# A weight stage used as two halves, with loads and casts at other places in their engines' order

### Which function is being tuned?

```python
proj = xn @ w_in[l]
qa, ka, va, qf, kf, vf, zf = jnp.split(proj, splits, axis=-1)
qa = rope(split_heads(qa, N_MOBA_HEADS), pos)
ka = rope(split_heads(ka, N_MOBA_HEADS), pos)
...
kmean = jnp.mean(kb.astype(jnp.float32), axis=3)
gate = jnp.einsum('bhtd,bhnd->bhtn', q.astype(jnp.float32), kmean)
...
_, top_idx = lax.top_k(gate, k_sel)
```

### What does the change do?

`stage` is treated as two halves of 128 x 1024 (512 KB). Each half has a semaphore of its own for its load, and each half cast counts by itself, so the load of a half waits only for the cast of the same half. The unchanged first loads (`INIT`) count apart. In SyncE's order the loads of the key weights stand at k = 31 (before: 32) and of the value weights at k = 33 (before: 35). In GpSimd's order both halves of a cast now stand together directly behind the step of the unit that last used the buffer: Q3 for the query weights, K7 for the key weights, V7 for the value weights. Before, the six half casts stood at k = 31, 32, 34, 35, 37 and 38.

```diff
@@ -177,10 +177,11 @@
     if MEM_A <= _p < MEM_A + 4:
         STG += [('m', 2 * (_p - MEM_A), 0), ('m', 2 * (_p - MEM_A) + 1, 0)]
     STG += [('w', _p + 2, b) for b in ((1, 0, 2) if _p else (2, 0, 1))]
-STGNO = {u: i + 3 for i, u in enumerate(STG)}
-CASTS = INIT + [u for u in STG if u[0] in 'wm']
-CASTNO = {u: i + 1 for i, u in enumerate(CASTS)}
-NCAST = len(CASTS)
+STGNO = {u: i for i, u in enumerate(STG)}
+CASTS = [u for u in STG if u[0] in 'wm']
+INITNO = {u: i + 1 for i, u in enumerate(INIT)}
+CASTNO = {u: len(INIT) + 2 * i + 2 for i, u in enumerate(CASTS)}
+NCAST = len(INIT) + 2 * len(CASTS)
 
 
 KTABS = [r for r, (kind, i) in enumerate(ROPE) if kind == 'K']
...
@@ -473,7 +475,7 @@
     def sp_init(j):
         kind, a, b = INIT[j]
         if j >= 2:
-            sp.wait_ge(s_wc, CASTNO[INIT[j - 2]])
+            sp.wait_ge(s_wc, INITNO[INIT[j - 2]])
         if j % 2 == 0:
             sp.dma_start(out=stage[:], in_=wh_d[a, b]).then_inc(s_stg, 16)
         else:
...
@@ -514,22 +516,27 @@
         else:
             sp.dma_start(out=csq2_d[i], in_=cs[r % 2][:, 0:2 * SQ]).then_inc(s_tout[r % 2], 16)
 
-    def sp_stage(u):
+    def sp_stage(u, h):
+
         k = STG.index(u)
         if k:
             pk, pi, pj = STG[k - 1]
             if pk in 'wm':
-                sp.wait_ge(s_wc, CASTNO[STG[k - 1]])
+                sp.wait_ge(s_wc, CASTNO[STG[k - 1]] - 1 + h)
             elif pk == 's':
                 sp.wait_ge(s_msq, pi + 1)
             else:
                 sp.wait_ge(s_memn, pi + 1)
-        else:
+        elif h == 0:
             sp.wait_ge(s_xn, 2 * NT)
             sp.wait_ge(s_sq, 2 * NT)
         kind, a, b = u
         src = wh_d[a, b] if kind == 'w' else (wckv_d[a] if kind == 'm' else mem_d[a])
-        sp.dma_start(out=stage[:], in_=src).then_inc(s_stg, 16)
+        sp.dma_start(out=stage[:, 1024 * h:1024 * h + 1024], in_=src[:, 1024 * h:1024 * h + 1024]).then_inc(s_half[h], 16)
+
+    def sp_stages(u):
+        sp_stage(u, 0)
+        sp_stage(u, 1)
 
     def sp_cs(p, r):
         R = RN(p, r)
...
@@ -642,13 +649,13 @@
                         if rope_end[r - 2] + 1 == k:
                             sp_cs(a, r)
                 if p == MEM_A - 1 and k in (1, 4, 8, 24):
-                    sp_stage({1: ('s', 0, 0), 4: ('s', 1, 0), 8: ('n', 0, 0), 24: ('n', 1, 0)}[k])
+                    sp_stages({1: ('s', 0, 0), 4: ('s', 1, 0), 8: ('n', 0, 0), 24: ('n', 1, 0)}[k])
                 if MEM_A <= p < MEM_A + 4 and k in (2, 8):
-                    sp_stage(('m', 2 * (p - MEM_A) + (k == 8), 0))
+                    sp_stages(('m', 2 * (p - MEM_A) + (k == 8), 0))
                 if p == 0 and k in (4, 28):
-                    sp_stage(('w', 2, {4: 0, 28: 1}[k]))
-                if p and p + 2 < NH and k in (28 if MEM_A - 1 <= p < MEM_A + 4 else 12, 32, 35):
-                    sp_stage(('w', p + 2, {32: 0, 35: 2}[k] if k >= 32 else 1))
+                    sp_stages(('w', 2, {4: 0, 28: 1}[k]))
+                if p and p + 2 < NH and k in (28 if MEM_A - 1 <= p < MEM_A + 4 else 12, 31, 33):
+                    sp_stages(('w', p + 2, {31: 0, 33: 2}[k] if k >= 31 else 1))
                 if k in (7, 15, 27):
                     sp_mix(4 * p + (7, 15, 27).index(k))
                 if k == 3 and p:
...
@@ -718,34 +725,23 @@
             dst = ((wk0, wk), (wq0, wq))[b][a][:]
         pool.tensor_copy(out=dst, in_=src[:].rearrange("p (a b) -> p a b", a=KC)).then_inc(s_wc, 1)
 
-    def pool_cast(u):
+    def pool_half(u, h):
+
         kind, a, b = u
-        pool.wait_ge(s_stg, 16 * (STGNO[u] + 1))
+        pool.wait_ge(s_half[h], 16 * (STGNO[u] + 1))
         if kind == 'w':
-            if a == 2 and b == 2:
+            if h == 0 and a == 2 and b == 2:
                 pool.wait_ge(s_unit, UDONE(0, 'K', 7))
-            else:
+            elif h == 0:
                 pool.wait_ge(s_unit, UDONE(a - 1, 'KQV'[b], (7, 3, 7)[b]))
-            pool.tensor_copy(out=(wk, wq, wvv)[b][:].rearrange("p a b -> p (a b)"), in_=stage[:]).then_inc(s_wc, 1)
-        else:
-            if a == 0:
+            dst = (wk, wq, wvv)[b]
+        else:
+            if h == 0 and a == 0:
                 pool.wait_ge(s_pv, NM * 7)
-            else:
+            elif h == 0:
                 pool.wait_ge(s_unit, UDONE(MEM_A + 1 + (a - 1) // 2, 'M', a - 1))
-            pool.tensor_copy(out=wm[:].rearrange("p a b -> p (a b)"), in_=stage[:]).then_inc(s_wc, 1)
-
-    def pool_half(u, h):
-
-        kind, a, b = u
-        if h == 0:
-            pool.wait_ge(s_stg, 16 * (STGNO[u] + 1))
-            if a == 2 and b == 2:
-                pool.wait_ge(s_unit, UDONE(0, 'K', 7))
-            else:
-                pool.wait_ge(s_unit, UDONE(a - 1, 'KQV'[b], (7, 3, 7)[b]))
-        ins = pool.tensor_copy(out=(wk, wq, wvv)[b][:].rearrange("p a b -> p (a b)")[:, 1024 * h:1024 * h + 1024], in_=stage[:, 1024 * h:1024 * h + 1024])
-        if h:
-            ins.then_inc(s_wc, 1)
+            dst = wm
+        pool.tensor_copy(out=flat(dst[:])[:, 1024 * h:1024 * h + 1024], in_=stage[:, 1024 * h:1024 * h + 1024]).then_inc(s_wc, 1)
 
     def pool_table(r):
         kind, i = ROPE[r]
...
@@ -794,6 +790,9 @@
                         pool_ropesum(a, 11)
                     if MOBA[a] and kind in 'KQ' and half:
                         pool_cos(a, ROPE.index((kind, i)))
+                    if p and a < NH - 1 and half and (kind, i) in (('Q', 3), ('K', 7), ('V', 7)):
+                        pool_half(('w', p + 2, 'KQV'.index(kind)), 0)
+                        pool_half(('w', p + 2, 'KQV'.index(kind)), 1)
                 if p == NH - 1 and k in (20, 26, 32):
                     if k == 20:
                         pool.wait_ge(s_unit, LASTU[15])
...
@@ -801,11 +800,11 @@
                 if (NM * p + k) % 6 == 0 and (NM * p + k) // 6 < 12:
                     pool_table((NM * p + k) // 6)
                 if MEM_A <= p < MEM_A + 4 and k in (6, 22):
-                    pool_cast(('m', 2 * (p - MEM_A) + (k == 22), 0))
+                    pool_half(('m', 2 * (p - MEM_A) + (k == 22), 0), 0)
+                    pool_half(('m', 2 * (p - MEM_A) + (k == 22), 0), 1)
                 if p == 0 and k in (2, 26, 32):
-                    pool_cast(('w', 2, {2: 2, 26: 0, 32: 1}[k]))
-                if p and p + 2 < NH and k in (31, 32, 34, 35, 37, 38):
-                    pool_half(('w', p + 2, (1, 0, 2)[(k - 31) // 3]), (k - 31) % 3)
+                    pool_half(('w', 2, {2: 2, 26: 0, 32: 1}[k]), 0)
+                    pool_half(('w', 2, {2: 2, 26: 0, 32: 1}[k]), 1)
 
     def pool_after():
         pool.wait_ge(s_pv, NM * 16)
```

More of the change, by code:

```diff
@@ L270, in build_program @@
     s_stg = sem("stage_in")
+    s_half = [sem("stage_half_in%d" % i) for i in range(2)]
     s_ws = [sem("ws_in%d" % i) for i in range(3)]
@@ L620, in sp_heads @@
     def sp_heads():
-        sp_stage(('w', 2, 2))
+        sp_stages(('w', 2, 2))
         rope_end = {}
@@ L719, in pool_init @@
         pool.tensor_copy(out=dst, in_=src[:].rearrange("p (a b) -> p a b", a=KC)).then_inc(s_wc, 1)
-    def pool_cast(u):
-        kind, a, b = u
-        pool.wait_ge(s_stg, 16 * (STGNO[u] + 1))
-        if kind == 'w':
-            if a == 2 and b == 2:
-                pool.wait_ge(s_unit, UDONE(0, 'K', 7))
-            else:
-                pool.wait_ge(s_unit, UDONE(a - 1, 'KQV'[b], (7, 3, 7)[b]))
-            pool.tensor_copy(out=(wk, wq, wvv)[b][:].rearrange("p a b -> p (a b)"), in_=stage[:]).then_inc(s_wc, 1)
-        else:
-            if a == 0:
-                pool.wait_ge(s_pv, NM * 7)
-            else:
-                pool.wait_ge(s_unit, UDONE(MEM_A + 1 + (a - 1) // 2, 'M', a - 1))
-            pool.tensor_copy(out=wm[:].rearrange("p a b -> p (a b)"), in_=stage[:]).then_inc(s_wc, 1)
     def pool_half(u, h):
         kind, a, b = u
-        if h == 0:
-            pool.wait_ge(s_stg, 16 * (STGNO[u] + 1))
-            if a == 2 and b == 2:
+        pool.wait_ge(s_half[h], 16 * (STGNO[u] + 1))
+        if kind == 'w':
+            if h == 0 and a == 2 and b == 2:
                 pool.wait_ge(s_unit, UDONE(0, 'K', 7))
-            else:
+            elif h == 0:
                 pool.wait_ge(s_unit, UDONE(a - 1, 'KQV'[b], (7, 3, 7)[b]))
-        ins = pool.tensor_copy(out=(wk, wq, wvv)[b][:].rearrange("p a b -> p (a b)")[:, 1024 * h:1024 * h + 1024], in_=stage[:, 1024 * h:1024 * h + 1024])
-        if h:
-            ins.then_inc(s_wc, 1)
+            dst = (wk, wq, wvv)[b]
+        else:
+            if h == 0 and a == 0:
+                pool.wait_ge(s_pv, NM * 7)
+            elif h == 0:
+                pool.wait_ge(s_unit, UDONE(MEM_A + 1 + (a - 1) // 2, 'M', a - 1))
+            dst = wm
+        pool.tensor_copy(out=flat(dst[:])[:, 1024 * h:1024 * h + 1024], in_=stage[:, 1024 * h:1024 * h + 1024]).then_inc(s_wc, 1)
     def pool_table(r):
@@ L895, in pe_w @@
         if n == 0:
-            pe.wait_ge(s_wc, CASTNO[('w', 1, 2)])
```

(9 more changed lines are left out.)

### What did one profiled run look like?

One profiled execution on the slowest core, in us unless ns is written; L12 is line 12 of the kernel. 1 busy time (PEld: TensorE's weight loads), 2 busy tenths in 40 slices (PEclk: granted clock), 3 DMA queues, 4 the chain that ended last, 5 costly groups with the idle time before them and its releaser, 6 DMA issues.

```text
span 2704.0 us, 63724 instructions; the slowest of 8 cores (2691.5 to 2704.0 us)
## 1 busy us (share of the span) xinstructions
PE 2566.8 (95%) x22838; PEld 1884.6 (70%) x22838; DVE 1537.2 (57%) x2622; ACT 1237.5 (46%) x2242; POOL 703.9 (26%) x500
## 2 busy tenths in 40 slices
PE   5998999999999999999999899899999999999996
PEld 4656767667677777777667565588888888844442
DVE  4776557777665455557777612567677767710004
ACT  4666664444455555664444444544444444421111
POOL 1022233333011101243332175811111111133223
PEclk9999999999999999999999899999999999999998
DMA  9945233434322112333442854276444444455454
GB/s 287 289 139 146 90 97 113 123 111 111 108 90 82 50 52 67 98 102 109 127 115 73 271 182 156 79 215 191 142 145 153 156 141 146 132 192 201 157 200 143
DMA packets 101492, 377.27 MB, mean 140 GB/s; under 512 B 11984, under 2 KB 32448, under 8 KB 78656
## 3 DMA queue, kind: packets, MB, share of 16 engines
q1 hardware_dynamic: 101184, 373.19, 43.3%
HBM read 346.91 MB, written 26.25 MB: 138 GB/s over the span
## 4 chain that ended last, share of the span: by engine, by line
PE 84%; DVE 6%; DMA 4%; issue 3%; ACT 1%; POOL 1%; SPq 1%; DVEq 0%; ACTq 0%; POOLq 0%
PE ps L1248 23%; PE ps L878 19%; PE ps L887 13%; PE ps L1264 10%; PE ps L1175 4%; PE ps L1055 4%; PE ps L1025 4%; DVE sb_dacc L1672 2%; DMA sb_stage<-wh 1%; PE ps L1273 1%; PE ps L1062 1%; DMA rk_d<-sb_rowt 1%; PE ps L1155 1%; PE ps L1137 1%; DVE sb_h L1885 1%
## 5 line engine op out<-in xcount | busy, mean ns | idle before, releaser
L1672 DVE TENSOR_TENSOR sb_dacc<-sb_P,sb_dacc 128x516 f32<-128x516 bf16 x576 | 475.5, 826 | 222.4 <-ACT sb_P L1345 165.3
L878 PE MATMUL ps<-sb_x,sb_wk 128*128 128x512 bf16 x1920 | 470.8, 385 | 1.4 <-DVE sb_VV L1712 0.9
L887 PE MATMUL ps<-sb_wv,sb_x 128*128 128x128 bf16 x7168 | 447.0, 219 | 3.1 <-POOL sb_wv L746 3.1
L887 PEld LDWEIGHTS ps<-sb_wv,sb_x 128*128 128x128 bf16 x7168 | 423.3, 98 | 16.5 <-issue 4.0
L878 PEld LDWEIGHTS ps<-sb_x,sb_wk 128*128 128x128 bf16 x1920 | 188.0, 99 | 181.4 <-issue 12.7
L1503 ACT ACTIVATE sb_y<-sb_t,sb_convb,sb_convw 128x512 f32<-128x512 f32 x176 | 143.4, 815 | 360.4 <-DVE sb_t L1854 360.3
L1055 PE MATMUL ps<-sb_P,sb_VV 128*128 128x258 bf16 (+1 forms) x1280 | 246.8, 275 | 31.9 <-DVE sb_P L1654 25.1
L1264 PE MATMUL ps<-sb_aT,sb_wd 128*128 128x512 bf16 x1232 | 266.1, 379 | 0.0
L1025 PE MATMUL ps<-sb_q,sb_kT 128*128 128x258 bf16 (+1 forms) x1280 | 248.6, 273 | 14.9 <-ACT sb_P L1345 11.3
L1344 ACT ACTIVATE sb_P<-ps,sb_fb,sb_rS 128x258 bf16<-128x258 f32 x320 | 181.7, 568 | 173.9 <-PE ps L1025 132.0
L1338 ACT ACTIVATE sb_P<-ps 128x516 bf16<-128x516 f32 x264 | 158.0, 600 | 167.1 <-PE ps L1025 143.4
(11 more groups left out here) (195 smaller groups left out, 3820.8 us busy)
## 6 DMA issues: line engine op xcount, KB each, us to landing
sb_ws<-wup SPq DMA_DIRECT2D x88, 1024.0 KB, 5.7
sb_stage<-wh SPq DMA_DIRECT2D x48, 1024.0 KB, 5.8
sb_ws<-wdn SPq DMA_DIRECT2D x64, 704.0 KB, 6.8
sb_xp<-xr SPq DMA_DIRECT2D x64, 512.0 KB, 9.8
sb_cs<-csk_d SPq DMA_DIRECT2D x64, 512.0 KB, 3.6
sb_ws<-wo SPq DMA_DIRECT2D x16, 1024.0 KB, 7.0
sb_m<-mask_d SPq DMA_DIRECT2D x42, 258.0 KB, 4.0
sb_cs<-csq_d SPq DMA_DIRECT2D x32, 258.0 KB, 3.0
```

What stands on the lines that cost most here:

```text
L878: ins = pe.matmul(ps[:, BANK[i], 0:n], lhsT=w[:, kc, :], rhs=src[:, kc, c0:c0 + n], start=(kc == 0), stop=(kc == KC - 1))
L887: ins = pe.matmul(ps[:, BANK[i], 128 * t:128 * t + 128], lhsT=src[:, kc, c0:c0 + 128], rhs=wvv[:, kc, :], start=(kc == 0), stop=(kc == KC ...
L1672: dve.tensor_tensor(out=dacc[:], in0=P[:], in1=dacc[:], op=ALU.add).then_inc(s_da, 1)
```

### How fast was the old version?

| what | value |
|---|---|
| kernel, median of 3 runs | 2702.36 us (2699.31 to 2703.62) |
| profiled execution, span of its slowest core | 2704.0 us |
| TensorE (PE) busy | 2566.8 us (95%) |
| VectorE (DVE) busy | 1537.2 us (57%) |
| ScalarE (ACT) busy | 1237.5 us (46%) |
| GpSimd (POOL) busy | 703.9 us (26%) |
| PE waited from 220 to 1480 us for DVE's masked P (L1654) | 20.0 us, 21 times |
| PE waited there for DVE's block sums (L1573), at the gate | 5.9 us, 8 times |
| DVE's masking of P (L1654) at 582.19 us and at 584.13 us | 0.42 us and 0.41 us |
| POOL waited for loads of `stage` ahead of its casts to wk and wv | 133.2 us, 25 times |

### What was expected?

TensorE, 95% busy and working in order, was taken to set the time over the heads. Gates +13 us, VectorE's backlog -5 us and value weights -3 us made +5 us, a little perhaps absorbed: 2706 us, range 2694 to 2717.

### Faster or slower?

About level: a run takes 0.27% more time than it did.

| | before | after |
|---|---|---|
| kernel, median | 2700.76 us | 2709.07 us |
| ratio, 95% interval | 1 | 1.0027 (1.0016 to 1.0037) |
| profiled execution, span of its slowest core | 2704.0 us | 2708.3 us |
| mean span of the 8 cores in it | 2698.6 us | 2702.6 us |
| stage of the heads, mean of the 8 cores | 1367.9 us | 1376.5 us |

The changed kernel is slower by 0.27%, 7.3 us of 2700.76. The medians are over all executions, slow ones among them, while the ratio is of the fast ones alone, so the loss is read from the ratio. The stage of the heads is counted from the first score matmul to the first one of the output projection; it grew by 8.6 us. The stretch ahead of it went from 159.8 to 157.0 us and the one behind it from 1170.9 to 1169.1 us. So the loss is in the heads. The last row adds up all the time in which PE was not busy; it grew by 9.7 us, and the waits by 9.1 us.

What follows compares the result with a forecast made beforehand.

Steps and rivals of the forecast that it cites:

- a sum of 5 us more: Over the heads: +13 us at the gates, -5 us from VectorE's backlog, -3 us for the value weights.
- a little of it absorbed: In the heads: a little of the +5 us may be absorbed where TensorE waits anyway; no size given.
- The place of the loss: Gates of seven heads: matmuls wait through the block sums for the last key's rotary sum, behind both key half casts.
- The heads without a gate: Heads that have no gate: they should not move.
- Its size: Last key's rotary sum at 1198.4 instead of 1196.55, 1.85 us late in each of 7 gated heads: +13 us.
- The refund: Five gated heads with masked probabilities: key cast moves ahead of VectorE's masking backlog, 1 us each, -5 us.
- The gain at the value weights: TensorE's waits for the cast of the value weights, 3.1 us in all, are removed: -3 us.
- The way to a faster kernel: Halves land before GpSimd needs them, VectorE's backlog shrinks more than the gate loses: about 2694 us; chance of faster 0.20.
- The wait of 2.42 us: TensorE behind VectorE's masking backlog: taken as the longest wait there, in the case for a faster kernel.

### Why was the prediction right, and which of its steps were off?

The prediction was 2706 us, from a sum of 5 us more and with a little of it absorbed; 2709 us were measured, and by the ratio the kernel is slower by 7.3 us. The main cause of the slowdown is the order in GpSimd's list: both half casts of the key weights, each behind the landing of its half, stand ahead of the last key's rotary sum, on which the block sums and the gate's matmuls wait. With only these two casts moved behind the sum the kernel went from a ratio of 1.0027 to 0.9977 of the kernel before, and TensorE's waits at the gates from 25.8 to 3.9 us. With only the sum held back in the kernel before, and nothing else changed, the ratio was 1.0028.

- **The place of the loss was right.** It was to be the gates of seven heads, and TensorE's waits there went from 5.8 to 25.8 us (mean of the cores). The heads without a gate were not to move: the stretch from the fourth gate to the fifth, most of which they are, took 530.3 us before and 529.2 us after, the gate's own wait left out.
- **Its size was too small.** The prediction had the sum come 1.85 us late, +13 us in seven heads; it was 20.0 us, 2.9 us a head. It let the load of the second half go out when the second query cast ends, gave it 4.8 us to land (from 1192.5 to 1197.3), between the 3.6 us of a 512 KB load and the 5.8 us of a 1 MB load, and put the sum behind that half's cast. The head from which this was worked out has no masked probabilities. In the two heads of that kind the second key half did take 4.8 us, and the gate waited 2.3 us more than before; in the five masked heads it took 5.6 us, and the gate waited 3.1 us more. So in the masked heads the landing was given 0.8 us too little, which is some 4 of the 7 us that were missing. A load of 258 KB of masks goes out right behind the halves in these heads and not in the other two; that it is the reason was not run by itself. The rest is 0.4 to 0.5 us in every head. In the one that the prediction read, the second query cast ended 0.4 us later than forecast, counted from the start of the query's product with the cosines (1189.78 us before, 1186.65 us after).
- **The refund had another cause, and was too small.** The prediction gave back 5 us, since casts would no longer run beside VectorE's masking. The waits for masked probabilities fell by 13.3 us, from 26.4 to 13.1 us. With the sum alone held back, every cast in its old place, they fell by 5.8 us for 12.4 us at the gates. With the two key casts behind the sum the gates waited 3.9 us, and the masked probabilities were awaited for 23.7 us again. At the rate of the held sum the 20.0 us at the gates give back some 9 us. So most of the refund is one wait turned into another: VectorE is late with the masks at the end of such a head, and while TensorE is held at the gate it falls less far behind the scores. This path the prediction did not have. Of the other 4 us, loads and casts by halves with every order as before gave 2.2 us (26.4 to 24.2), which leaves less than 2 us to the casts' new place, where 5 us were forecast. This split is worked out and was not run by itself. VectorE's masking took as long as before in all, 117.5 us a core against 117.7 us.
- **That a cast slows a masking beside it is seen.** In the kernel before, 0.85, 0.92 and 1.08 us were taken beside casts in one head, and over all cores 0.87 us in the median of 117 maskings beside casts, against 0.42 us of 1197 alone. The Trainium skill says in "GPSIMD Engine Reference", section 1 (Specifications), that GpSimd's SBUF interfaces are shared with VectorE, with contention where its instruction has two SBUF inputs; the masking has two, and the trace agrees.
- **The gain at the value weights was much smaller.** -3 us was taken from one core, where a single wait of 2.8 us made nearly all of it. The mean of the cores was 0.5 us before and 0 after. The waits for the value weights did go.
- **The halves have a gain that was not forecast.** With loads and casts by halves and every order as before the kernel took 0.998 (0.997 to 0.999) of the time before, about 5 us less. The waits do not show it, and its cause is open.
- **The sum came out near by errors that offset, and that was luck.** The gates lost 7 us more than forecast, the refund was 8.3 us larger, the value weights gave 2.5 us less, and 2.8 us more behind ScalarE's values stood in no term. The terms as measured make +9.0 us, the stage of the heads grew by 8.6 us, and the time by 7.3 us.
- **The way to a faster kernel** was to have the halves land before GpSimd comes to them, and VectorE's backlog shrink by more than the gates lose. The halves did not land in time, and the backlog gave back 13.3 of 20.0 us. Even with the halves there, the two casts themselves would have stood in the way: with one half ahead of the sum the gates waited 9.6 us, and the time was that of before, 0.9999 (0.9987 to 1.0011). The wait of 2.42 us that the prediction called the longest for masked probabilities was not: on the same core one of 4.57 us stands at 1488 us, and it stayed at 4.27 us.

### What carries over to other kernels?

On an engine that works in order, put a copy that waits for a load behind the small operation that another engine's next step needs, even if the copy's buffer is free sooner. "As early as possible" is a rule for the load; the cast has slack until its weights are used, and the rotary sum has none. When a wait grows, look at the waits behind it before adding up: an engine that was late may catch up in it, and the sum of the two tells the cost, not the longer one.

Let the window in which waits are counted end behind the stage. With the sum alone held, a count to 1490 us misses one wait of 4.3 us on seven of eight cores, as it had slid past the mark: the waits for masked probabilities seem to fall by 10.0 us instead of 5.8, and the sum of the waits to grow by 4.6 us instead of 8.9. PE's idle time over the whole stage, 8.2 us more, is a good check on such a count.

### What did the runs show of the hardware?

Two halves of 512 KB, sent one behind the other, land after 4.9 us in the median, hardly sooner than one load of 1 MB with 5.8 us (5.2 and 5.8 us where both are read on the same core). The two are not alike: of the key weights in the seven heads with a gate the first half took 4.2 us and the second 5.4 us (means of the cores), the second 4.8 us in the two heads without masked probabilities and 5.6 us in the five with them.

A masking of 128x258 on VectorE takes 0.42 us in the median by itself and 0.87 us beside a cast of 128x1024 on GpSimd. Taking the key casts away from the maskings did not shorten VectorE's masking in sum, 117.7 us a core before and 117.5 us after: only 47 of 1848 maskings on all cores ran beside a key cast before, and 10 after.
